# A decoder layer with four mixers and routed experts: a load of x moved to another queue, a slot read moved, a reload split in two

### Which function is being tuned?

```python
# S = 1024 tokens, D = 1024, 16 experts of width 256, float32
mod = silu(c) @ w_ada + b_ada                  # six rows: shift, scale, gate, twice
u = x * (1.0 + scale_a) + shift_a
y = hybrid_mixer(u, ...)                       # projection w_in, four attentions, gates, w_out
x = layer_norm(ALPHA * x + (1.0 + gate_a) * y) # called x1 in the kernel
v = x * (1.0 + scale_f) + shift_f
# routed_moe(v): each token goes to 2 experts; the assignments, sorted by expert,
# are padded into 128-row blocks
h = silu(x_blk @ w_exp_gate[e]) * (x_blk @ w_exp_up[e])
yb = h @ w_exp_down[e]
y = sum over a token's two blocks of yb * weight
x = layer_norm(ALPHA * x + (1.0 + gate_f) * y)
```

### What was edited?

Three edits. The eight loads of x leave ScalarE's queue and stand in SyncE's, behind the four chunks of `w_ada` and ahead of the projection's weights. TensorE no longer reads two slots at the head of a block; it reads the one that the down product uses, after the first three of the 24 gate and up matmuls. The return of x1 fills the buffers in the order 4..7, 0..3, and its first half waits for the gate products of the last block but one instead of the last.

```diff
-        x1_again = uT_
+        x1_again = [uT_[:, (j + 4) % NT, :] for j in range(NT)]
...
                              ).then_inc(ada_front_in[i], 16)
+            for j in range(NT):
+                sp.dma_start(xn[j], t["x"][0, j * P:(j + 1) * P, :]).then_inc(x_in, 16)
             sp.wait_ge(ada_used, 1)
...
             blocks(sp, load_block)
-            sp.wait_ge(gu_ready, NB)
             for j in range(NT):
-                sp.dma_start(x1_again[:, j, :], scratch["x1"][j * P:(j + 1) * P, :]).then_inc(xr_in[j % 2], 16)
+                if j % 4 == 0:
+                    sp.wait_ge(gu_ready, NB - 1 + j // 4)
+                sp.dma_start(x1_again[j], scratch["x1"][j * P:(j + 1) * P, :]).then_inc(xr_in[j // 4], 16)
...
-            def gate_up(b, r, slot):
+            def gate_up(b, r, slot_asked):
...
                 for k in range(KT):
+                    if k == 1 and slot_asked is not None:
+                        slot = pe_slot(slot_asked)
...
                 last.then_inc(gu_ready, 1)
+                return slot if slot_asked is not None else None
...
             def pe_block(b, r, least):
-                slot = pe_slot(b)
-                slot_before = pe_slot(b - 1) if least >= 1 else None
                 if least < NB - 1:
                     rows_T(b + 1, 1 - r, least + 1)
-                gate_up(b, r, slot)
+                slot_before = gate_up(b, r, b - 1 if least >= 1 else None)
...
             def add_x1(j):
                 if j == 0:
-                    for i in range(2):
-                        pe.wait_ge(xr_in[i], 16 * NT)
+                    pe.wait_ge(xr_in[0], 16 * NT)
...
-            for j in range(NT):
-                act.dma_start(xn[j], t["x"][0, j * P:(j + 1) * P, :]).then_inc(x_in, 16)
...
-                        v.scalar_tensor_tensor(full, x1_again[:, j, :], ALPHA, pick_sum(j), ALU.mult, ALU.add
+                        dve.wait_ge(xr_in[j // 4], 16 * NT)
+                        v.scalar_tensor_tensor(full, x1_again[j], ALPHA, pick_sum(j), ALU.mult, ALU.add
                                                ).then_inc(x1_added, 1)
```

More of the change, by code:

```diff
@@ L1329, in add_x1 @@
                 if j == 0:
-                    for i in range(2):
-                        pe.wait_ge(xr_in[i], 16 * NT)
+                    pe.wait_ge(xr_in[0], 16 * NT)
                 for hf in range(2):
-                    mm(pick_sum(j)[:, hf * HALF:(hf + 1) * HALF], alpha_ident, x1_again[:, j, hf * HALF:(hf + 1) * HALF],
+                    mm(pick_sum(j)[:, hf * HALF:(hf + 1) * HALF], alpha_ident, x1_again[j][:, hf * HALF:(hf + 1) * HALF],
                        start=True, stop=False)
```

### Where does the old version spend its time?

The page is one execution under the profiler, slowest core; times in us unless marked ns, Lnnn a source line. Parts: engine busy times, 40 slices in busy tenths (PEclk is TensorE's granted clock), DMA queues, the critical chain, the costliest instruction groups (busy, mean ns, idle before and its releaser), DMA issues.

```text
span 2032.8 us, 24850 instructions
## 1 busy us (share of the span) xinstructions
PE 1725.4 (85%) x8095; PEld 1298.5 (64%) x8096; DVE 1202.2 (59%) x2088; ACT 677.7 (33%) x1307; POOL 422.8 (21%) x344
## 2 busy tenths in 40 slices
PE   1887599989998886688999999999995498898975
PEld 1566478777787655566788888887442366666642
DVE  4549998989898867636223233322553756555637
ACT  0333333333443445446212121210022244454522
POOL 0000222243333201153000000000331233334322
PEclk9888799999999988899999999999997599999988
DMA  9163467769779572211322122211230478866546
GB/s 315 63 165 84 112 175 197 197 176 230 175 185 190 142 101 75 76 42 42 88 52 73 48 64 52 73 39 66 93 136 32 145 253 285 279 216 220 173 170 223
DMA packets 264842, 280.58 MB, mean 138 GB/s; under 512 B 65448, under 2 KB 216800, under 8 KB 264704
## 3 DMA queue, kind: packets, MB, share of 16 engines
q1 hardware_dynamic: 241232, 220.54, 38.9%
q0 software_dynamic: 10336, 37.55, 5.8%
q10 hardware_dynamic: 13176, 21.21, 3.5%
HBM read 266.27 MB, written 67.77 MB: 164 GB/s over the span
## 4 chain that ended last, share of the span: by engine, by line
PE 60%; DVE 20%; DMA 7%; issue 7%; ACT 4%; SPq 2%; POOL 1%; ACTq 0%; DVEq 0%; POOLq 0%
PE psS L1179 6%; PE psS L1180 6%; PE psS L1181 6%; PE psS L1234 5%; PE psS L1307 3%; DVE isel L1873 3%; DVE top L1872 3%; PE pb L973 3%; PE pb L974 2%; PE pb L975 2%; DMA oT<-in_w_exp_up 2%; PE pb L1289 2%; PE pb L1290 2%; PE pb L1291 2%; PE psT L1121 2%
## 5 line engine op out<-in xcount | busy, mean ns | idle before, releaser
L1179 PE MATMUL psS<-uhi_r,ring_r 128*128 128x512 f32 x512 | 200.4, 391 | 3.6 <-DVE ring_r L2028 3.6
L1427 ACT ACTIVATE SR<-SR,negm 128x128 f32<-128x128 f32 (+7 forms) x192 | 108.4, 565 | 276.8 <-DVE negm L1914 276.7
L1181 PE MATMUL psS<-uhi_r,ring_r 128*128 128x512 f32 x512 | 200.2, 391 | 0.0
L1180 PE MATMUL psS<-uT_r,ring_r 128*128 128x512 f32 x512 | 200.2, 391 | 0.0
L973 PE MATMUL pb<-uhi_r,ring_r 128*128 128x512 f32 x384 | 165.8, 432 | 11.4 <-DVE ring_r L1815 11.4
L1872 DVE MAX8 top<-isel 128x8 f32<-128x384 f32 (+5 forms) x192 | 170.8, 890 | 2.5
L1873 DVE MATCH_REPLACE8 isel<-top,isel 128x384 f32<-128x384 f32 (+5 forms) x192 | 168.1, 876 | 0.0
L974 PE MATMUL pb<-uT_r,ring_r 128*128 128x512 f32 x384 | 155.0, 404 | 0.0
L975 PE MATMUL pb<-uhi_r,ring_r 128*128 128x512 f32 x384 | 154.6, 403 | 0.0
L1547 ACT ACTIVATE SR<-psS 128x1024 f32<-128x1024 f32 x32 | 32.9, 1029 | 350.3 <-PE psS L1181 350.3
L1753 POOL TENSOR_TENSOR ring_r<-oT,uT_r 128x1024 fp32r<-128x1024 f32 x31 | 98.8, 3187 | 197.1 <-ACT uT_r L1589 197.0
(11 more groups left out here) (350 smaller groups left out, 3786.5 us busy)
## 6 DMA issues: line engine op xcount, KB each, us to landing
ring<-in_w_in SPq DMA_DIRECT2D x63, 512.0 KB, 4.1
oT<-in_w_exp_gate SPq DMA_DIRECT2D x31, 1024.0 KB
oT<-in_w_exp_up SPq DMA_DIRECT2D x31, 1024.0 KB
isel<-in_w_exp_down SPq DMA_DIRECT2D x31, 1024.0 KB
block_results<-attn ACTq DMA_DIRECT2D x31, 512.0 KB, 5.7
attn_r<-qk_leading SPq DMA_DIRECT2D x52, 256.0 KB, 5.3
attn_r<-qk_remaining SPq DMA_DIRECT2D x51, 256.0 KB, 6.0
qk_leading<-oT_r SPq DMA_DIRECT2D x48, 256.0 KB, 3.0
```

The costliest lines, as they stand in the source:

```text
L1179: mm(o, whi, hi, start=(k == 0), stop=False)
L1180: mm(o, whi, lo, start=False, stop=False)
L1181: last = mm(o, wlo, hi, start=False, stop=(k == KT - 1))
```

### How fast was the old version?

| | us |
|---|---|
| median of 3 runs | 2030.34 (2021.69 to 2032.02) |
| the profiled execution, its own time | 2034.54 |
| its span in the trace | 2032.8 |
| TensorE busy | 1725.4 (85%) |
| VectorE busy | 1202.2 (59%) |
| ScalarE busy | 677.7 (33%) |
| GpSimd busy | 422.8 (21%) |
| VectorE's product of one chunk of `w_ada` | 0.49 + 5.47 |

### What did the forecast say?

The program was taken as one chain on one core, changed in three places: 6 + 8 + 6 = 20 us off 2030.3 gives 2010, stated as 2011 us, range 2002 to 2022.

### Did it help?

Faster: a run takes 1.4% less time than it did.

The changed kernel takes 2001.51 us (median of 4 runs, 1998.97 to 2004.73) beside 2026.01 us for the kernel before on the same chip (median of 4, 2020.92 to 2032.02): 24.5 us less by the medians. The ratio of the two kernels' runs is given as 0.9858 with a 95% interval of 0.9826 to 0.9890, or 28.8 us less with 22 to 35 in the interval.

What follows compares the result with a forecast made beforehand.

Steps and rivals of the forecast that it cites:

- 6 us at the start by the moved loads of x: Start: with x queued behind the modulation chunks, VectorE's split of the first projection weight starts at about 44 instead of 49.97.
- 8 in the expert blocks by the slot reads: Expert blocks: one slot read goes, the other moves behind queued work, removing part of TensorE's 24.1 us issue wait.
- 6 at the end by the earlier return of x1: End: half of x1 issued earlier, additions start 7 us sooner, gathers perhaps 3, first row statistics about 6.
- Early blocks wait for weights anyway, and loop branches stay, so I count a third: 8 us.: Expert blocks: only a third of the 24.1 us issue wait ahead of row transposes, in 25 blocks, counts as gain.
- 6 us and not 10: Start: modulation ready near 39 instead of 50, but the projection weight landing near 42.8 limits the gain to 6 us.
- The way to a slower end: Expert blocks: read amid products stops TensorE up to 1.7 us in all 31 blocks, giving 2040 us; slower 0.04.

### Why the forecast had the direction and missed the size

The forecast was a sum of three gains, 20 us in all: 6 us at the start by the moved loads of x, 8 in the expert blocks by the slot reads, 6 at the end by the earlier return of x1.

**The main cause of the measured gain is the slot read.** At the head of each block TensorE's sequencer read two slots from a table into registers, with little or nothing queued behind it, and the engine stood. With the reads changed alone the kernel took 2007.54 us beside 2030.49, 19.5 us less by its ratio of 0.9904, of 28.8 us with all three edits (23.0 of 24.5 by the medians). With only the unused read left out, it was 9.7 us less. With a second read put beside the one amid the products of the changed kernel, the time was the same within the intervals (ratios 0.9864 and 0.9858). So a read costs about a third of a microsecond where the engine has nothing queued, and a tenth or less where matmuls are queued.

**The step that failed is "Early blocks wait for weights anyway, and loop branches stay, so I count a third: 8 us."** TensorE's issue wait ahead of the row transposes was 24 to 25 us, and I let only a third of it count, on two grounds. Both were wrong. Of the 25.0 us of issue wait before, 11.6 lay within the first 15 of the 30 intervals between blocks, which I had held by their weights. These 15 intervals took 169.0 to 175.2 us in the three traces with both reads at the head and 159.4 to 162.2 in the four with the reads moved, so the early blocks gained as well as the late ones. The clock doesn't explain it: with about 15 us at the lower clock in each, these intervals took 169.0 us where only x was moved and 162.1 in the changed kernel. And the loop, whose branches the change left alone, kept an issue wait of 0.3 us: the branches cost nothing that shows. Instead of 8 us the edit was worth 19.5. The forecast should have taken the issue wait as all reads, and then asked what the next wait would be.

That next wait is there. Ahead of the hidden rows' transposes TensorE now waits 17.3 us for VectorE, where it waited 5.9. The chain of waits of the changed kernel, start, us and what, shows one such block:

```profile
1908.46 1.90 ACT uT_r L1590
1910.47 0.45 issue
1910.91 1.22 DVE ring_r L2220
1912.13 0.34 DVE attn L2239
1912.59 0.43 DVE attn L2243
1913.07 0.44 PE pb L1303 x2
```

VectorE splits the next block's weights (L2220) before it multiplies this block's hidden rows (L2239, L2243), so the hidden rows come late once TensorE is sooner. This takes back 11.4 us of the 24.7 that the issue wait lost. The blocks became 16.2 us shorter in this trace and 20.8 to 21.9 in three others with the reads moved, in which less of the stretch ran at the lower clock (13.8 to 14.8 us, against 21.7 in this trace and 27.7 before). The busy times of these stretches say the same, each row with stretch, its length, busy us of TensorE, its weight loads, VectorE, ScalarE and GpSimd, granted clock, DMA share and GB/s. First the kernel before, then the changed one, then the one with the reads alone:

```profile
1602.00:1944.00 342.00, 304.23 (x1219) 210.75 (x1219) 201.71 (x193) 160.29 (x147) 128.55 (x88) 0.96 0.68 225
```

```profile
1588.00:1913.40 325.40, 300.56 (x1219) 207.97 (x1219) 203.88 (x193) 158.58 (x146) 128.54 (x88) 0.97 0.70 237
```

```profile
1591.50:1911.20 319.70, 297.33 (x1219) 205.31 (x1220) 201.33 (x193) 158.96 (x146) 128.16 (x88) 0.98 0.71 241
```

With the same 1219 matmuls TensorE's idle time falls from 37.8 us (342.00 less 304.23) to 24.8 and 22.4, and its busy time falls by 3.7 and 6.9, as the granted clock rises from 0.96 to 0.97 and 0.98. So in these traces the idle time makes most of the gain in the blocks and the clock the rest; whether the clock's part comes of the moved reads is not shown.

**That the sum came near is in part luck.** Alone, the move of x brought 2 us (at most 5.5 in its interval) and the split return of x1 3 us (at most 8), where 6 were forecast for each. Two terms that may have been too large made up for a part of the one that was too small.

**The start gained what was forecast, in the trace.** The steps were: the chunks of `w_ada` land as fast as VectorE takes them, the modulation is ready near 39 us, and the projection's weight that lands near 42.8 sets the split, so 6 us and not 10. VectorE's products did end at 39.0 us, but the modulation was ready only at 41.4: the forecast had left out TensorE's last sum (1.87 us) and two short steps of VectorE behind it. That cost nothing, since the weight's copy started at 42.80 and set the split of u, which began 6.5 us sooner. In the whole time it shows less surely: about 2 us less with this edit alone, and 5.5 us between the kernels with and without it where the other two edits were in both.

**The end went nearly as forecast.** The forecast had the additions of x1 start 7 us sooner, the gathers 3, and the first row statistics 6. The addition no longer waits for its load, and started 1.33 us after the start of the last result's evacuation instead of 8.41; the gathers start about 3 us sooner against the blocks. The first row statistics came 5.0 us sooner against the last row transpose in this trace, and 5.0 to 6.4 in three others with this edit. The first gathers' landing, and not the addition, now holds the sums (3.12 us of wait). With this edit alone the time fell by 3 us, within an interval that holds zero.

**The way to a slower end did not happen.** It had the read amid the products drain TensorE's queue and stop it up to 1.7 us in every block. With one read there no delay shows in the blocks at the full clock, and with two the matmuls came 0.12 us late on average and 0.38 at most. The Trainium skill, on its page "Perfetto Trace Analysis", section "Sequencer Loop", has the sequencer push engine instructions into a queue and execute control instructions itself. Taken so, the queued matmuls go on during a read, and the trace agrees: with one read there, the matmuls kept their pitch of 0.23 to 0.24 us.

### What carries over to other kernels?

Here a register read cost its engine time mainly where nothing was queued: put it behind a few matmuls, ahead of the place that needs the value, and leave out reads whose value nothing uses. Where the profile puts a wait down to "issue", take all of it as removable until a row shows another wait under it, and then look for the engine that comes late next. Here that was VectorE, with the next block's work ahead of this one's, and it took back 11.4 of 24.7 us. A gain of 6 us at the head of a program of 2 ms can be plain in the trace and still drown in runs that scatter by 15 to 27 us.

### What did the runs show of the hardware?

Each read of a slot into a TensorE register at the head of a block costs about 0.4 us of issue wait (25.0, 13.4 and 0.2 us in 30 blocks with two, one and no read there), though the trace shows no instruction for it. Behind three queued matmuls two reads cost 0.12 us a block on average, and one read nothing that shows. One read stays exposed in both kernels, ahead of the last block's down product: TensorE waits 0.6 us for issue there.

In the execution with the split return of x1 alone, TensorE's granted clock fell to 1.2 GHz in five late blocks, each time around a wait of 1.47 to 2.59 us for VectorE that was followed, after two 128-column transposes, by an issue wait of 1.39 to 1.67 us. Its block stage took 363.1 us instead of 342.5, with 61.7 us of it at the lower clock instead of 27.7. The Trainium skill's page "TensorE: Matmul & The Clock Gate", section "HAM oscillation — how this bites in real kernels", tells of a kernel whose recurring waits send the engine back to the lower clock at every tile. This trace agrees in that the clock fell again and again, with 0.63 us matmuls in place of 0.39.

The issue wait is not needed for a fall. In the changed kernel, without it, the clock fell three times among the blocks, each time 1.2 to 1.3 us after the end of a wait of 1.88 to 2.11 us for VectorE. The first of them:

```profile
1727.61 0.44 PE L1303 MATMUL pb<-ident_sb,attn 128*128 128x128 f32 x2 [1.88 <-DVE attn L2243]
1728.18 1.29 PE L1273 MATMUL psT<-ident_sb,attn 128*128 128x128 f32 x8
1729.13 0.77 PE L1294 MATMUL pb<-uT_r,attn_r 128*128 128x512 f32 x1
1729.70 0.63 PE L1295 MATMUL pb<-ring_r,attn_r 128*128 128x512 f32 x1
```

With the reads alone changed the clock didn't fall between 1606 and 1911 us, but the changed kernel shows that moving the reads doesn't by itself keep it up.
